# Key pages in a block layout, transposed by VectorE instead of TensorE

## The edit

Each key page is loaded so that partition 32*i + t//4 holds dimensions 128*i to 128*i+127 of the keys t of one group of four. VectorE's transpose, which turns each 32x32 block by itself, then puts the dimensions on the partitions, two pages with one instruction. The queries and the new keys are loaded with their dimensions in the same order. TensorE no longer transposes key pages, and its products read the keys with a stride of 128 elements. ScalarE adds the bias to the logits, which VectorE did before.

```diff
-        pk, pz, pw = [S0, S1, S4], [S2, S3], [S2, S3]
+        pz, pw = [S2, S3], [S2, S3]
...
-            sp.dma_start(qs[:], q_cols.rearrange("c p n -> p c n")).then_inc(E("q_cols_in"), 16)
-            sp.dma_start(ks[:], k_cols.rearrange("c p n -> p c n")).then_inc(E("small_in"), 16)
+            for i in range(4):
+                sp.dma_start(qs[rows_in(i)], q_cols[i].rearrange("(c r) n -> r c n", r=R)).then_inc(E("q_cols_in"), 16)
+            for i in range(4):
+                sp.dma_start(ks[rows_in(i)], k_cols[i].rearrange("(c r) n -> r c n", r=R)).then_inc(E("small_in"), 16)
...
-                        sp.wait_ge(E("k_turned1"), 2 * old + 2)
+                        sp.wait_ge(E("k_turned"), 2 * old + 2)
...
-                        sp.dma_start(page[:, n % SLOTS, b:b + 1, :], src.rearrange("g p n -> p g n")).then_inc(E(f"page_in{n % SLOTS}"), 16)
+                        if keys:
+                            sp.dma_start(page[:, n % SLOTS, b], src.rearrange("g t (i d) -> i (g t) d", d=P)).then_inc(E(f"page_in{n % SLOTS}"), 16)
+                        else:
+                            sp.dma_start(page[:, n % SLOTS, b:b + 1, :], src.rearrange("g p n -> p g n")).then_inc(E(f"page_in{n % SLOTS}"), 16)
...
-            def turn_keys():                                   # TensorE
-                for n, (gi, p) in enumerate(KEY_ROUNDS):
...
-                            for c in range(4):
-                                mm = nc.tensor.transpose(pk[(4 * n + b) % 3][:, c], page[:, n % SLOTS, b, c * P:(c + 1) * P], ident[:])
-                            mm.then_inc(E(f"k_turned{e}"), 1)
+            def keys_of(n, b, c):
+                return k_turned[n % 2][:, b, :, rows_in(c)].rearrange("p s t -> p t s")
...
-                        for e in range(2):
-                            pe.wait_ge(E(f"k_copied{e}"), 2 * (PAGES * gi + p) + 2)
-                        products(flat(pz[r % 2])[:, 0:P], gi, lambda b, c: k_turned[(PAGES * gi + p) % 2][:, b, c])
+                        pe.wait_ge(E("k_turned"), 2 * (PAGES * gi + p) + 2)
+                        products(flat(pz[r % 2])[:, 0:P], gi, lambda b, c: keys_of(PAGES * gi + p, b, c))
...
-            def key_copies():                                  # ScalarE
...
-                        nc.scalar.activation(k_turned[n % 2][:, 2 * half], pk[(4 * n + 2 * half) % 3][:], ACT.Copy).then_inc(E("k_copied0"), 1)
+            def logits():
...
+                    nc.scalar.activation(ex[:, gi, p * P:p * P + keys], flat(pz[r % 2])[:, 0:keys], ACT.Identity, bias=row_bias[:]).then_inc(E("z_out"), 1)
...
-            def key_copies():                                  # VectorE
+            def turn_keys():
                 for n, (gi, p) in enumerate(KEY_ROUNDS):
                     for half in range(2):
...
-                        dve.wait_ge(E("k_turned1"), 2 * n + half + 1)
-                        nc.vector.tensor_copy(k_turned[n % 2][:, 2 * half + 1], pk[(4 * n + 2 * half + 1) % 3][:]).then_inc(E("k_copied1"), 1)
+                        if half == 0:
+                            dve.wait_ge(E(f"page_in{n % SLOTS}"), page_count(n))
+                        two = slice(2 * half, 2 * half + 2)
+                        nc.vector.transpose(k_turned[n % 2][:, two].rearrange("p b c n -> p (b c n)"),
+                                            page[:, n % SLOTS, two].rearrange("p b n -> p (b n)")).then_inc(E("k_turned"), 1)
-
-            def logits():
...
-                    nc.vector.tensor_scalar(ex[:, gi, p * P:p * P + keys], flat(pz[r % 2])[:, 0:keys], row_bias[:], None, ALU.add).then_inc(E("z_out"), 1)
```

More of the change, by code:

```diff
@@ L2343 @@
 WEIGH_AT = (0.0, 4.03)
-PE_AT = {"invert": (0.15, 1.33, 3.63, 3.99, 5.68, 6.54, 7.4, 3.16, 8.54, 8.81, 11.04, -8.81), "advance": (8.78, 13.13, 15.62, 17.51), "gates": (-43.46,), "prepare": (-11.29, -9.32, -8.2, -6.08, -3.83, -1.65), "scores": (2.45,), "turn_keys": (0.27, -12.67), "values": (0.05, 1.58, -30.63)}
-ACT_AT = {"chain": (0.39, 3.41, 5.61, 7.0, 8.66, 10.05, -15.22), "advance": (4.41, 13.94), "gates": (-30.77, -41.18), "norms": (1.8, 3.3), "prepare": (-11.03, -9.42, -6.95, -35.25, -4.14, -2.8), "key_copies": (-0.12, 0.18), "weigh": (4.28, 11.47, 19.75), "weights": (0.21, -27.8), "head_norms": (24.61, 27.8)}
-DVE_AT = {"chain": (1.78, 4.08, 6.31, 7.59, -3.32, 9.05, -26.25, 10.9), "advance": (8.78, 15.6, 19.33), "gates": (-45.59, -26.31, -16.57), "norms": (2.18, 4.76), "prepare": (-10.62, -20.88, -5.18, -3.84, -1.84, -27.46), "key_copies": (0.33, -3.45), "logits": (2.42,), "weigh": (6.1, 13.38, 19.37, -26.87), "keep": (2.15,), "finish": (26.05, 30.08, 22.45, 25.02)}
+PE_AT = {"invert": (0.15, 1.33, 3.63, 3.99, 5.68, 6.54, 7.4, 3.16, 8.54, 8.81, 11.04, -8.81), "advance": (8.78, 13.13, 15.62, 17.51), "gates": (-43.46,), "prepare": (-11.29, -9.32, -8.2, -6.08, -3.83, -1.65), "scores": (2.45,), "values": (0.05, 1.58, -30.63)}
+ACT_AT = {"chain": (0.39, 3.41, 5.61, 7.0, 8.66, 10.05, -15.22), "advance": (4.41, 13.94), "gates": (-30.77, -41.18), "norms": (1.8, 3.3), "prepare": (-11.03, -9.42, -6.95, -35.25, -4.14, -2.8), "logits": (2.42,), "weigh": (4.28, 11.47, 19.75), "weights": (0.21, -27.8), "head_norms": (24.61, 27.8)}
+DVE_AT = {"chain": (1.78, 4.08, 6.31, 7.59, -3.32, 9.05, -26.25, 10.9), "advance": (8.78, 15.6, 19.33), "gates": (-45.59, -26.31, -16.57), "norms": (2.18, 4.76), "prepare": (-10.62, -20.88, -5.18, -3.84, -1.84, -27.46), "turn_keys": (0.33, -3.45), "weigh": (6.1, 13.38, 19.37, -26.87), "keep": (2.15,), "finish": (26.05, 30.08, 22.45, 25.02)}
 POOL_AT = {"levels": (-57.98,)}
@@ L2455, in rows_in, with page_count @@
             return slice(w * j, w * j + w)
+        def page_count(n):
+            return 64 * (n // SLOTS + 1)
         def flat_in(t):
@@ L2717, in advance @@
                     mm.then_inc(E("o_mm"), 1)
-            def turn_keys():
-                for n, (gi, p) in enumerate(KEY_ROUNDS):
[L2721 to L2724, removed]
-                        for e in range(2):
-                            b = 2 * half + e
-                            q = 4 * n + b - 3
-                            at_least(pe, E(f"k_copied{q % 2}"), q // 2 + 1)
-                            for c in range(4):
-                                mm = nc.tensor.transpose(pk[(4 * n + b) % 3][:, c], page[:, n % SLOTS, b, c * P:(c + 1) * P], ident[:])
-                            mm.then_inc(E(f"k_turned{e}"), 1)
+            def keys_of(n, b, c):
+                return k_turned[n % 2][:, b, :, rows_in(c)].rearrange("p s t -> p t s")
             def products(out, gi, moving):
@@ L2743, in scores @@
                     at_least(pe, E("z_out"), r - 1)
+                    if p == 0:
+                        pe.wait_ge(E("q_ready"), gi + 1)
+                    if r == 0:
+                        pe.wait_ge(E("masks_out"), 1)
                     if p < PAGES:
-                        for e in range(2):
-                            pe.wait_ge(E(f"k_copied{e}"), 2 * (PAGES * gi + p) + 2)
-                        products(flat(pz[r % 2])[:, 0:P], gi, lambda b, c: k_turned[(PAGES * gi + p) % 2][:, b, c])
+                        pe.wait_ge(E("k_turned"), 2 * (PAGES * gi + p) + 2)
+                        products(flat(pz[r % 2])[:, 0:P], gi, lambda b, c: keys_of(PAGES * gi + p, b, c))
                     else:
@@ L2762, in values @@
                     if p == 0:
-                        pe.wait_ge(E("k_copied0"), 2 * len(KEY_ROUNDS))
                         at_least(pe, E("o_kept"), gi)
@@ L2766, in values @@
                     if p < PAGES:
-                        pe.wait_ge(E(f"page_in{n % SLOTS}"), 64 * (n // SLOTS) + 64)
+                        pe.wait_ge(E(f"page_in{n % SLOTS}"), page_count(n))
                     for b in range(4):
@@ L2772, in values @@
                 yield value_time(G, 0) + PE_AT["values"][2]
-                pe.wait_ge(E("k_copied1"), 2 * len(KEY_ROUNDS))
                 for gi in range(G):
@@ L2779, in _ @@
             pe.wait_ge(E("masks_made"), 1)
-            pe.wait_ge(E("small_in"), 48)
+            pe.wait_ge(E("small_in"), 96)
             nc.tensor.matmul(first[:, 0:1], pick_t[:], bias[:], start=True, stop=True)
@@ L2786, in _ @@
             mm.then_inc(E("masks_turned"), 1)
-            pe.wait_ge(E("q_ready"), G)
-            pe.wait_ge(E("masks_out"), 1)
-            interleave(invert(), advance(), gates(), prepare(), scores(), turn_keys(), values())
+            interleave(invert(), advance(), gates(), prepare(), scores(), values())
         @block.scalar
@@ L2888, in advance @@
                     step.then_inc(E("u_out"), 1)
-            def key_copies():
[L2891 to L2896, removed]
-                        nc.scalar.activation(k_turned[n % 2][:, 2 * half], pk[(4 * n + 2 * half) % 3][:], ACT.Copy).then_inc(E("k_copied0"), 1)
+            def logits():
+                for r, (gi, p) in enumerate(ALL_ROUNDS):
+                    keys = P if p < PAGES else T_S
```

(27 more changed lines are left out.)

## What the kernel has to compute

```python
def stick_breaking_block(q_blk, q_pos, k, v, k_pos, bias):
    z = (jnp.einsum('bqhd,bkhd->bhqk', q_blk, k) * (SB_HEAD_DIM ** -0.5)
         + bias[None, :, None, None])
    mask = k_pos[None, :] < q_pos[:, None]
    log_not = jnp.where(mask, jax.nn.log_sigmoid(-z), 0.0)
    between = lax.cumsum(log_not, axis=3, reverse=True) - log_not
    a = jnp.where(mask, jnp.exp(jax.nn.log_sigmoid(z) + between), 0.0)
    return jnp.einsum('bhqk,bkhd->bqhd', a, v)

def gather_past(cache, l):
    rows = cache[:, :, l][page_table]      # 8 sequences x 16 pages x 128 keys x 8 heads x 64, f32
    return rows.reshape(rows.shape[0], -1, SB_HEADS, SB_HEAD_DIM)
```

## The kernel as it stood

| what | us |
|---|---|
| three runs, median (lowest to highest) | 2364.03 (2361.04 to 2366.49) |
| the profiled execution: its own time | 2363.2 |
| its span in the trace | 2361.5 |
| TensorE busy in the span | 2272.0 (96%) |
| VectorE busy | 1644.3 (70%) |
| ScalarE busy | 1057.1 (45%) |
| first to last transpose of a key page, TensorE | 1227.9 to 1371.1 |

### Profiler output for the unedited kernel

The page is one execution under the profiler, slowest core; times in us unless marked ns, Lnnn a source line. Parts: engine busy times, 40 slices in busy tenths (PEclk is TensorE's granted clock), DMA queues, the critical chain, the costliest instruction groups (busy, mean ns, idle before and its releaser), DMA issues. The chain is left out here.

```text
span 2361.5 us, 47384 instructions
## 1 busy us (share of the span) xinstructions
PE 2272.0 (96%) x18644; PEld 2019.1 (86%) x18644; DVE 1644.3 (70%) x2774; ACT 1057.1 (45%) x1919; POOL 48.9 (2%) x108
## 2 busy tenths in 40 slices
PE   7999999999999999999969999899999999999998
PEld 7999999987879888888858866578999999997786
DVE  7766766656885487677657898657676766655886
ACT  7322222234554667566645555435522323233453
POOL 0000000000000100000010001010000000000000
PEclk9999999999999999999979999899999999999999
DMA  5343333365463233233258878723243432437454
GB/s 161 103 137 117 108 128 102 116 214 187 134 187 108 63 75 69 54 59 74 37 153 294 277 254 310 235 79 118 59 159 102 130 121 87 151 116 237 128 166 153
DMA packets 356274, 328.40 MB, mean 139 GB/s; under 512 B 103929, under 2 KB 264057, under 8 KB 356112
## 3 DMA queue, kind: packets, MB, share of 16 engines
q1 hardware_dynamic: 356112, 326.16, 44.5%
HBM read 254.63 MB, written 71.47 MB: 138 GB/s over the span
## 5 line engine op out<-in xcount | busy, mean ns | idle before, releaser
L1242 PE MATMUL a_q<-a_uh,a_p_hi 128*128 128x352 f32 x672 | 233.6, 348 | 0.6 <-ACT a_xp L1333 0.6
L1244 PE MATMUL a_q<-a_uh,a_p_lo 128*128 128x352 f32 x672 | 216.6, 322 | 0.0
L1243 PE MATMUL a_q<-a_ul,a_p_hi 128*128 128x352 f32 x672 | 216.1, 322 | 0.0
L1242 PEld LDWEIGHTS a_q<-a_uh,a_p_hi 128*128 128x128 f32 x672 | 126.6, 188 | 23.5 <-issue 21.6
L1243 PEld LDWEIGHTS a_q<-a_ul,a_p_hi 128*128 128x128 f32 x672 | 127.1, 189 | 0.1
L1244 PEld LDWEIGHTS a_q<-a_uh,a_p_lo 128*128 128x128 f32 x672 | 126.2, 188 | 0.0
L884 PE MATMUL c_q<-c_b_hi,c_a_hi 128*128 128x512 f32 x264 | 105.4, 399 | 3.9 <-DVE c_a_lo L783 3.0
L884 PE MATMUL a_q<-a_b_hi,a_a_hi 128*128 128x512 f32 x264 | 103.7, 393 | 3.2 <-DVE a_a_lo L783 3.0
L885 PE MATMUL c_q<-c_b_hi,c_a_lo 128*128 128x512 f32 x264 | 104.7, 396 | 0.0
L886 PE MATMUL c_q<-c_b_lo,c_a_hi 128*128 128x512 f32 x264 | 104.6, 396 | 0.0
L886 PE MATMUL a_q<-a_b_lo,a_a_hi 128*128 128x512 f32 x264 | 102.9, 390 | 0.0
(11 more groups left out here) (735 smaller groups left out, 7635.9 us busy)
## 6 DMA issues: line engine op xcount, KB each, us to landing
b_page<-in_cache_k SPq DMA_DIRECT2D x128, 256.0 KB, 4.2
b_page<-in_cache_v SPq DMA_DIRECT2D x128, 256.0 KB, 4.3
a_w_raw<-in_ffn_gu SPq DMA_DIRECT2D x44, 512.0 KB, 5.1
c_w_raw<-in_ffn_gu SPq DMA_DIRECT2D x44, 512.0 KB, 5.0
a_a_raw<-hid_rows SPq DMA_DIRECT2D x66, 256.0 KB, 2.7
c_a_raw<-hid_rows SPq DMA_DIRECT2D x66, 256.0 KB, 2.7
a_p_raw<-in_w_in SPq DMA_DIRECT2D x28, 512.0 KB, 4.2
a_raw_d<-in_ffn_d SPq DMA_DIRECT2D x11, 1024.0 KB, 5.0
```

The costliest lines, as they stand in the source:

```text
L1242: nc.tensor.matmul(self.pm[at % 2][:, 0:TB], wh, self.uh[t][:, c], start=(c == 0), stop=False)
L1243: nc.tensor.matmul(self.pm[at % 2][:, 0:TB], wh, self.ul[t][:, c], start=False, stop=False)
L1244: mm = nc.tensor.matmul(self.pm[at % 2][:, 0:TB], wl, self.uh[t][:, c], start=False, stop=(c == KC - 1))
```

## A guess before measuring

TensorE bounded the key rounds (144 of 150 us busy), then VectorE would: 141 us work plus 8 idle, 149 against 150; second group 3 to 5 us late, small loads 1 or 2; about +4, so 2368 us, between 2346 and 2398.

## Timing with the edit

Slower: a run takes 12.5% more time than it did.

The changed kernel takes 2660.59 us (median of four runs, 2658.29 to 2664.87) against 2363.89 us before: a ratio of 1.1253, 95% interval 1.1235 to 1.1272. That is 297 us slower; 2368 us was forecast.

The account below looks back on a forecast made before the run.

Parts of the forecast that it names:

- The step that failed: Key page loads: 512-byte pieces instead of 2 KB, on DMA engines 78 to 93% busy, could add 10 to 30 us.
- the sum of +4 us: Whole kernel: key rounds 149 against 150 us, second group 3 to 5 us late, small loads 1 or 2 us more.
- The move of the bottleneck: Key rounds: TensorE falls by 68.2 us to some 76, VectorE goes from 117.6 to 141 us and becomes the limit.
- Everything behind the key rounds is unchanged: Stages after the key rounds: no change in time.
- The stride: Products in the key rounds: reading moving keys with a stride of 128 elements could add 10 to 30 us.
- The clock: Key rounds: TensorE, half idle, may lose its full clock; no size given.
- The small loads: Ahead of the gate loads: six more small loads of queries and keys cost 1 or 2 us.

Follow-up runs that it names:

- whole rows: The changed kernel with key pages loaded as before, one row of 2 KB to each of 128 partitions: 2367.11 us, ratio 1.0006.

## Afterwards

### Why the prediction was wrong

The change was forecast at 2368 us, range 2346 to 2398. It took 2660.59 us, 297 us more than before. The main cause is the order of dimensions in the new key load: its outermost dimension is four, the transfer ran on four of 16 DMA engines, and a page of 256 KB took 3.3 us (79 GB/s) instead of under 1 us. With that load's pieces walked 128 outermost and everything else left as changed, the kernel took 2367.91 us against 2365.38 us for the old one (its keys then lie in the wrong places, so this shows the cause and is no cure), and with four outermost put into the old load the old kernel took 2582.78 us.

**The step that failed** is "Key pages move in pieces of 512 bytes instead of 2 KB, on DMA engines that are 78 to 93% busy there ... Either would add 10 to 30 us". It priced the load by the size of its pieces and took for granted that all 16 engines would share it; the sum of +4 us had nothing for it, and the range 30 us at most. The size was nearly harmless: 296 GB/s with pieces of 512 bytes, 0.8 us of kernel time against whole rows, which is within the noise. The number of engines was the 300 us. Once one knows that four engines carry it, the trace of the kernel before prices it: 128 pieces of 84 ns for a page of 2 KB rows over four engines are 2.7 us, 10.8 us a round and some 345 us for 32 rounds against 150. The Trainium skill, "DMA: Bandwidth & Descriptors", section "Rules for kernel authors", says that an outermost dimension of size c under 16 confines the whole transfer to at most c engines. The traces agree: four to six packets under way in the change, four or five with four outermost in the old kernel, 13 to 23 in the changed kernel with 128 outermost.

**The move of the bottleneck** from TensorE to VectorE did not come in the changed kernel, where both engines wait most of the time. With the pages spread over all engines it did. The forecast had 141 us of work on VectorE and some +4 us; there VectorE had 142.5 us of work in the key rounds, its 64 transposes 76.4 us (77 forecast), TensorE 122.4 us, and the kernel was 1.002 times the old one (1.0009 to 1.003), 2.5 us slower. That the sums lie so close is in part luck. The key rounds were to take 149 us, with 8 us of idle time on VectorE; they took 156, with 13.5 us idle. And "Everything behind the key rounds is unchanged" did not hold: by the profiles the stage behind the one with the key rounds began 10 us later than in the old kernel and the execution ended only 5 us later; no run shows where the rest came back. So with a load that spreads the rest of the change gained nothing either: TensorE lost 68 us of transposes and got 40 us of longer products, and VectorE, which was already 78% busy, got transposes of 76 us in place of copies and logits of 54 us.

**The stride** of 128 elements in the products was put down as something that might cost 10 to 30 us. It cost TensorE 40 us: the products went from 35.2 us to 74.9 us in the key rounds (median of one from 273 to some 412 ns). That was on an engine that now had slack, 122 of 156 us busy with the pages spread, and all of the change beside the spread cost the kernel 2.5 us; what the stride alone cost it is not shown, as no run took it away. The Trainium skill, "SBUF — State Buffer", section "Door 1: The DMA port swizzle", describes 16-byte lines in the memory and a penalty for each access that crosses into a new one; here each element is at least 512 bytes from the one before it, and the products took twice as long.

**The clock** did fall: 0.65 granted over the changed key rounds, TensorE busy 138 of 450 us, against 0.97 before. It followed from the waiting and was not its cause: with the pages spread the clock was 0.91, and the strided products took much the same time at either level (rows at the end).

**The small loads** of queries and keys, eight instead of two, were priced at 1 or 2 us. They kept SyncE 2.6 us longer, and the first key page was issued 9.3 us after the stage's first load instead of 6.7. The gates did not wait for them: VectorE got the gates' sums 15.5 us after that first load, against 16.5 us before, as its 16 copies of the queries took 3.5 instead of 4.9 us.

### What to carry to other kernels

Before the size of a transfer's pieces, look at the outermost dimension of its source, the side that was varied here: with four there, four DMA engines carried the load, and with 128 all of them were full. The sign in a trace is an engine waiting for DMA while DMA's share is low and its rate is flat (here 30% and 79 GB/s). To cut a page into several transfers that each spread is a cure only if the issuing engine can afford the issues: with four transfers a page, each with 32 outermost, the kernel took 2629.58 us, as SyncE needed 12.8 us for the 16 issues of a round. And moving work from a full engine to one at 78% is worth at most what that engine has left.

### What the runs showed of the hardware

One issue of a three-dimensional load of 128 pieces of 512 bytes held SyncE for 562 ns where the plain load of 128 rows took 333 ns, and with the instructions around it 0.80 us; I had expected 0.35 us. When the DMA engines fall behind, the issue itself grows: its median was 3052 ns in the change (the shortest 607 ns), close to the 3.3 us of a page on four engines. It looks like a slow issue and is, as far as the trace tells, SyncE waiting for the DMA engines.

The strided products do not follow TensorE's clock. The products of one round (32 instructions) at a granted clock of 0.50, which is 1.2 GHz, two rounds in the changed kernel and one in the kernel with the pages spread:

```profile
1265.00:1267.50 2.50, 2.38 (x32) 1.80 (x32) 0.50 0.30 79
1278.30:1280.70 2.40, 2.35 (x32) 1.79 (x32) 0.50 0.32 86
...
1232.00:1234.30 2.30, 2.20 (x32) 1.70 (x32) 0.50 1.19 291
```

At 1.00 (2.4 GHz), three rounds in the kernel with the pages spread, and behind the "..." one without a stride in the kernel before:

```profile
1239.10:1241.60 2.50, 2.42 (x32) 1.59 (x32) 1.00 1.19 290
1300.00:1302.40 2.40, 2.31 (x32) 1.60 (x32) 1.00 1.10 275
1304.10:1306.50 2.40, 2.26 (x32) 1.66 (x32) 1.00 1.10 276
...
1299.80:1301.00 1.20, 1.08 (x32) 0.81 (x32) 1.00 0.98 350
```

2.20 to 2.38 us at half the clock, 2.26 to 2.42 us at the full one, and 1.08 us without the stride: so it is the reading of the keys, and not the clock, that sets the pace of these products. No row has products without a stride at half the clock.
